# Gate/up blocks: four row-block pairs instead of three by 7 products, all low parts on VectorE

**Trace summary.** How to read it: one execution, slowest core, us unless ns; L and a number is a source line. 1 busy time by engine, 2 the same in 40 slices (tenths; PEclk the granted TensorE clock), 3 DMA queues, 4 the chain that set the end, 5 groups by cost and what they waited for, 6 DMA issues and landing times.

```text
span 2084.4 us, 24295 instructions
## 1 busy us (share of the span) xinstructions
PE 2078.1 (100%) x9454; PEld 1724.9 (83%) x9454; DVE 1607.0 (77%) x1777; ACT 1154.7 (55%) x1402; POOL 77.2 (4%) x87
## 2 busy tenths in 40 slices
PE   9999999999999999999999999999999999999999
PEld 8888888888888888888888888888888888888887
DVE  5466578889888897888566666578889888887887
ACT  6444556555556554646666655466555556554653
POOL 2000000000000000000011001000000000000000
PEclk9999999999999999999999999999999999999999
DMA  9655547666676667655554454447666676667654
GB/s 329 206 174 180 180 146 254 227 202 207 217 240 204 210 213 225 211 191 202 194 185 166 150 191 164 163 162 250 220 204 213 209 235 204 220 210 229 207 193 150
DMA packets 209373, 424.16 MB, mean 203 GB/s; under 512 B 8720, under 2 KB 9328, under 8 KB 209008
## 3 DMA queue, kind: packets, MB, share of 16 engines
q1 hardware_dynamic: 202720, 398.50, 55.4%
q0 software_dynamic: 6544, 24.16, 5.5%
HBM read 399.56 MB, written 2.10 MB: 193 GB/s over the span
## 4 chain that ended last, share of the span: by engine, by line
PE 98%; DVE 1%; ACT 0%; DMA 0%; SPq 0%; issue 0%
PE acc L1586 19%; PE acc L1588 19%; PE acc L1587 19%; PE acc L1445 10%; PE acc L1449 10%; PE acc L1447 10%; PE tr L1588 2%; PE tr L1586 2%; PE tr L1587 2%; PE tr L1493 2%; PE tr L1753 0%; DMA raw<-in_a_w_in_dram 0%; PE tr L1556 0%; PE tr L1727 0%; PE tr L1737 0%; PE tr L1745 0%
## 5 line engine op out<-in xcount | busy, mean ns | idle before, releaser
L729 ACT ACTIVATE w_hi<-raw 128x1024 fp32r<-128x1024 f32 x360 | 367.0, 1052 | 198.5 <-PE acc L1588 185.1
L1136 DVE TENSOR_TENSOR w_lo<-raw,w_hi 128x1024 fp32r<-128x1024 f32 x320 | 379.8, 1220 | 30.1 <-ACT w_hi L729 30.1
L1586 PE MATMUL acc<-w_hi,a_hi 128*128 128x512 f32 x896 | 350.4, 391 | 0.0
L1588 PE MATMUL acc<-w_hi,a_lo 128*128 128x512 f32 x896 | 348.8, 389 | 0.0
L1587 PE MATMUL acc<-w_lo,a_hi 128*128 128x512 f32 x896 | 348.6, 389 | 0.0
L1445 PE MATMUL acc<-w_hi,a_hi 128*128 128x512 f32 x640 | 254.6, 398 | 0.2 <-DVE a_lo L968 0.2
L1449 PE MATMUL acc<-w_hi,a_lo 128*128 128x512 f32 x640 | 249.7, 390 | 0.0
L1447 PE MATMUL acc<-w_lo,a_hi 128*128 128x512 f32 x640 | 249.2, 389 | 0.0
L942 DVE TENSOR_TENSOR w_lo<-raw,w_hi 128x1024 fp32r<-128x1024 f32 x127 | 153.5, 1225 | 118.0 <-ACT w_hi L567 118.0
L718 ACT ACTIVATE s_hi<-raw 128x1536 fp32r<-128x1536 f32 x84 | 124.7, 1484 | 187.5 <-PE acc L1588 187.5
L718 ACT ACTIVATE s_hi<-sums_b 128x1024 fp32r<-128x1024 f32 x168 | 172.7, 1055 | 72.0 <-DVE sums_b L1131 64.6
(11 more groups left out here) (219 smaller groups left out, 3513.7 us busy)
## 6 DMA issues: line engine op xcount, KB each, us to landing
raw<-in_ffn_w_down_dram SPq DMA_DIRECT2D x68, 1024.0 KB, 5.0
raw<-in_ffn_w_gate_dram SPq DMA_DIRECT2D x46, 1024.0 KB, 5.2
raw<-in_ffn_w_up_dram SPq DMA_DIRECT2D x46, 1024.0 KB, 5.1
raw<-in_ffn_w_gate_dram SPq DMA_DIRECT2D x84, 512.0 KB, 4.4
raw<-in_ffn_w_up_dram SPq DMA_DIRECT2D x84, 512.0 KB, 5.5
raw<-in_a_w_in_dram SPq DMA_DIRECT2D x30, 1024.0 KB, 5.3
w_lo<-raw POOLq DMA_DIRECT2D x40, 512.0 KB, 4.4
raw<-in_ffn_w_down_dram SPq DMA_DIRECT2D x40, 512.0 KB, 4.8
```

Of the source, the lines that this page charges most:

```text
L729: nc.scalar.activation(w_hi[:, m % RING, :, :], src, ACT.Copy).then_inc(hi_split, 1)
L1136: nc.vector.tensor_tensor(w_lo[:, m % RING, :, :], raw[:, slot, half * HG:(half + 1) * HG, :], w_hi[:, m % RING, :, :].bitcast(F32), ALU.s ...
L1586: nc.tensor.matmul(bank[:, :], hi, rhs_hi, start=start, stop=False)
L1588: return nc.tensor.matmul(bank[:, :], lo, rhs_hi, start=False, stop=stop)
```

**Timings so far.**

- time, median of 3: 2087.15 us
- the profiled execution: 2086.11 us, its span 2084.4 us
- TensorE matmuls (PE): busy 100% of the span
- VectorE (DVE): busy 77%
- ScalarE (ACT): busy 55%
- DMA: 424.16 MB, mean 203 GB/s
- granted TensorE clock: 1.0 throughout
- chain that ended last: PE 98%, DVE 1%
- accumulating transfers (`w_lo<-raw`): 40 of 512 KB, median 4.4 us to landing

**Computes.**

```python
def swiglu_ffn(x, norm_g, w_gate, w_up, w_down):
    h = rms_norm(x, norm_g)
    return (jax.nn.silu(h @ w_gate) * (h @ w_up)) @ w_down

for layer in range(2):
    x = x + (sgu_mixer(x) if layer == 0 else attention(x))
    x = x + swiglu_ffn(x, ffn_norm[layer], w_gate[layer], w_up[layer], w_down[layer])
```

**Patch.** In the 20 blocks of kind "chunk" (chunks 1 to 10 of both layers) pair 3 moves from plain half groups (`g3`, `u3`) to a fourth 7-product pair `s3`. No item is in `ADDED` any more, so VectorE makes the low parts of all plain half groups that are left (`g4` to `g7`, `u4` to `u7`). Items and loads have a new order, and ScalarE has one of its own. The activations' forms of four pairs have to fit: of each pair three forms stay in `f_hi`/`f_lo`, and the fourth is written over a block of the activations that a pair doesn't read (`in_place`, pairs 0 and 1) or into a small tile (`f4_hi`/`f4_lo`, pairs 2 and 3), by casts of its own. Blocks of other kinds keep their number of pairs.

```diff
-    WINO, WINO_H = 3, 2
+    WINO, WINO_H = 4, 2
...
-              "chunk": items("g3 g4 g5 g6 s0 g7 u7 s1 u3 u4 s2 u5 u6"),
+              "chunk": items("g4 g5 g6 s0 g7 s1 u4 s2 u5 s3 u6 u7"),
...
-             "chunk": loads_of("g3 g4,g5 g6,s0,g7 u7,s1,u3 u4,s2,u5 u6"),
+             "chunk": loads_of("g4 g5,g6 g7,s0,s1,u4 u5,s2,s3,u6 u7"),
...
-    ADDED = {"chunk": items("g5 g6"), "first": [], "down 0": [], "down 1": [], "down middle": []}
+    ADDED = {"chunk": [], "first": [], "down 0": [], "down 1": [], "down middle": []}
+
+
+    ACT_ORDERS = {"chunk": items("g4 g5 g6 g7 s0 s1 u4 s2 u5 s3 u6 u7")}
...
                         else:
-                            hooks = {("g", 6): [lambda: sums(k, 0)], ("u", 7): [lambda: sums(k, 1)],
-                                     ("u", 4): [lambda: sums(k, 2)]}
+                            hooks = {("g", 7): [lambda: sums(k, 1)], ("u", 4): [lambda: sums(k, 2)],
+                                     ("u", 5): [lambda: sums(k, 3)]}
                             if c > c0:
-                                hooks[("g", 4)] = [lambda: gate_sums(c - 1)]
-                                hooks[("g", 5)] = [lambda: hidden(c - 1)]
-                                hooks[("g", 6)].insert(0, lambda: dve.wait_ge(staged, b0 + c - NC))
+                                hooks[("g", 5)] = [lambda: gate_sums(c - 1)]
+                                hooks[("g", 6)] = [lambda: hidden(c - 1), lambda: dve.wait_ge(staged, b0 + c - NC),
+                                                   lambda: sums(k, 0)]
                                 hooks[("s", 0)] = [lambda: hidden_lo(c - 1, c0)]
...
-                    operands = a_hi, a_lo, f_hi, f_lo
+                    def a_form(q, f):
+                        if f < 3:
+                            return f_hi[:, q, f * P:(f + 1) * P], f_lo[:, q, f * P:(f + 1) * P]
+                        if q < 2:
+                            return a_hi[:, HG * q, P:2 * P], a_lo[:, HG * q, P:2 * P]
+                        return f4_hi[:, q - 2, :], f4_lo[:, q - 2, :]
```

More of the change, by code:

```diff
@@ L128, in yoco_kernel @@
         reads = SLOT_READ[layer]
-        reads += [("half group", hg - 6 + 2 * n) for n in range(RAW)]
+        reads += [[("half group", hg - 6 + 2 * n)] for n in range(RAW)]
         for p, (c0, c1) in enumerate(PARTS):
@@ L140, in yoco_kernel @@
                     DOWN_LOAD.setdefault((layer, p), []).append(len(reads) - RAW)
-                    reads += [("half group", hg + 2 * g + 2) for g in range(c1 - c0)]
+                    reads += [[("half group", hg + 2 * g + 2)] for g in range(c1 - c0)]
                     hg += 2 * (c1 - c0)
@@ L162, in yoco_kernel @@
                         LOAD_OF[k, item], BOTH_OF[k, item] = len(reads) - RAW, n_both[slot]
[L163 to L166, removed]
+                    reads.append([("pair", PAIR_OF[k, item[1]] + 1) if item[0] == "s" else
+                                  ("added", HG_OF[k, item]) if item in ADDED[kind(k)] else
+                                  ("half group", HG_OF[k, item] + 1) for item in load])
         assert hg % RING == 0 and len(reads) % RAW == 0
@@ L273, in yoco_kernel @@
             sums_b = sb("sums_b", [P, 4, CH], F32, part)
[L274 to L277, removed]
+            f_hi = sb("f_hi", [P, WINO, 3 * P], F32R, part)
+            f_lo = sb("f_lo", [P, WINO, 3 * P], F32R, part)
+            f4_hi = sb("f4_hi", [P, WINO - 2, P], F32R, part)
+            f4_lo = sb("f4_lo", [P, WINO - 2, P], F32R, part)
+            fh_hi = sb("fh_hi", [P, WINO_H, 3 * P], F32R, part)
+            fh_lo = sb("fh_lo", [P, WINO_H, 3 * P], F32R, part)
         with ExitStack() as part:
@@ L303, in yoco_kernel, with in_place, h_spare @@
         x_banks = [None, acc[2], acc[1], tr]
+        def in_place(rows, first=0):
+            return rows[:, first:first + 4:2, P:2 * P]
+        def h_spare(p):
+            return 0 if p in DOWN_PAIRS else 4 * (PARTS[p][1] - PARTS[p][0])
         def x0_bank(kk):
@@ L390, in slot_free @@
             def slot_free(layer, n):
[L392 to L398, removed]
+                for what, count in SLOT_READ[layer][n - RAW]:
+                    if what == "pair":
+                        sp.wait_ge(s_split, count)
+                    elif what == "added":
+                        sp.wait_ge(lo_added[count % RING], 16 * n_added(count))
+                    else:
+                        sp.wait_ge(lo_split, n_split(count))
             def block_loads(k, w_first, w_second, n):
@@ L728, in plain_hi, with forms_hi_part @@
                 src = raw[:, slot, half * HG:(half + 1) * HG, :]
-                nc.scalar.activation(w_hi[:, m % RING, :, :], src, ACT.Copy).then_inc(hi_split, 1)
+                ins = nc.scalar.activation(w_hi[:, m % RING, :, :], src, ACT.Copy)
                 if m in ADDED_HG:
                     nc.scalar.activation(w_lo[:, m % RING, :, :], src, ACT.Copy, scale=-1.0).then_inc(neg_ready, 1)
-            def forms_hi_part(n, dst):
+                else:
+                    ins.then_inc(hi_split, 1)
+            def forms_hi_part(n, dst, fourth, rest=None):
                 act.wait_ge(forms_ready, n)
-                nc.scalar.activation(dst[:, :, :], sums_b[:, 0:dst.shape[1], :], ACT.Copy).then_inc(forms_hi, 1)
+                pairs_n = dst.shape[1]
+                nc.scalar.activation(dst[:, :, :], sums_b[:, 0:pairs_n, 0:3 * P], ACT.Copy)
+                ins = nc.scalar.activation(fourth, sums_b[:, 0:2, 3 * P:4 * P], ACT.Copy)
+                if rest is not None:
+                    ins = nc.scalar.activation(rest[:, :, :], sums_b[:, 2:pairs_n, 3 * P:4 * P], ACT.Copy)
+                ins.then_inc(forms_hi, 1)
             def feed_forward(layer, norm, last_save, last_lhs):
@@ L757, in block_hi @@
                 def block_hi(k, hooks):
-                    for item in order(k):
+                    for item in ACT_ORDERS.get(kind(k), order(k)):
                         slot, count = in_slot(LOAD_OF[k, item])
@@ L776, in feed_forward @@
                         if c == 0:
-                            hooks = {("g", 5): [lambda: forms_hi_part(FORMS[k], f_hi)], ("u", 3): [last_lhs],
+                            hooks = {("g", 5): [lambda: forms_hi_part(FORMS[k], f_hi, in_place(a_hi), f4_hi)], ("u", 3): [last_lhs],
                                      ("s", 0): [last_save]}
                         elif c > c0:
-                            hooks = {("g", 4): [lambda: read_p1((layer, "chunk", c - 1))], ("g", 5): [lambda: silu(c - 1)],
+                            hooks = {("g", 5): [lambda: read_p1((layer, "chunk", c - 1))], ("g", 6): [lambda: silu(c - 1)],
                                      ("s", 0): [lambda: hidden_hi(c - 1, c0)]}
                         else:
-                            hooks = {("g", 4): [lambda: read_p1((layer, "down", p - 1, 1))]}
+                            hooks = {("g", 5): [lambda: read_p1((layer, "down", p - 1, 1))]}
                         block_hi(k, hooks)
@@ L790, in feed_forward @@
                                   ("u", 2): [lambda: hidden_hi(c1 - 1, c0)],
-                                  ("u", 3): [lambda: forms_hi_part(FORMS[layer, "down", p, 0], fh_hi)]})
+                                  ("u", 3): [lambda: forms_hi_part(FORMS[layer, "down", p, 0], fh_hi, in_place(h_hi))]})
                         block_hi((layer, "down", p, 1), {("g", 3): [lambda: read_p1((layer, "down", p, 0))]})
@@ L808, in feed_forward @@
                     first = {1: [lambda: read_p1(k)], 2: [lambda: silu(c1 - 1)], 3: [lambda: hidden_hi(c1 - 1, c0)]}
-                    middle = {("g", 2): [lambda: forms_hi_part(FORMS[km], fh_hi)]}
+                    middle = {("g", 2): [lambda: forms_hi_part(FORMS[km], fh_hi, in_place(h_hi, h_spare(p)))]}
                     last = {1: [lambda: read_p1(km)]}
@@ L937, in split @@
                     return
-                dve.wait_ge(hi_split, m + 1)
+                dve.wait_ge(hi_split, n_split(m + 1) if isinstance(m, int) else m + (1 - qkv_split))
                 src = raw[:, j // 2 % RAW, (j % 2) * HG:(j % 2 + 1) * HG, :]
@@ L996, in forms_end, with forms_lo_part @@
                 nc.vector.tensor_tensor(s4, a12, s2, ALU.add).then_inc(forms_ready, 1)
-            def forms_lo_part(count, hi, lo):
+            def forms_lo_part(count, hi, lo, fourth_hi, fourth_lo, rest_hi=None, rest_lo=None):
                 dve.wait_ge(forms_hi, count)
-                nc.vector.tensor_tensor(lo[:, :, :], sums_b[:, 0:lo.shape[1], :], hi[:, :, :].bitcast(F32), ALU.subtract)\
-                    .then_inc(forms_lo, 1)
+                pairs_n = lo.shape[1]
+                nc.vector.tensor_tensor(lo[:, :, :], sums_b[:, 0:pairs_n, 0:3 * P], hi[:, :, :].bitcast(F32), ALU.subtract)
+                ins = nc.vector.tensor_tensor(fourth_lo, sums_b[:, 0:2, 3 * P:4 * P], fourth_hi.bitcast(F32), ALU.subtract)
+                if rest_hi is not None:
```

(50 more changed lines are left out.)

**Outcome.** Change in run time: +0.48%.

| | time, median | against before |
|---|---|---|
| before | 2086.99 us (4 runs, 2086.69 to 2087.15) | |
| after | 2096.98 us (4 runs, 2096.73 to 2097.18) | 1.0048, 95% interval [1.0033, 1.0063] |

The account below looks back on a forecast made before the run. The prediction took VectorE, 1.3 to 1.5 us a block above TensorE's 41.75 us, to bound the blocks. 20 us of waits less 13 us saved gave +7 us (+5 at 1.3 us), hence 2093 us, 8 in 10 between 2081 and 2102.

Parts of the forecast that it names:

- The saving on TensorE: In each of the 20 changed blocks 24 matmuls become 21, saving 0.66 us a block, about 13 us in all.
- VectorE's demand: VectorE's work in a changed block rises from 37.3 to 43.8 us, or near 43.2 when short gaps close too.
- the large gaps: VectorE's three large idle times in a block before the change: 0.81, 1.31 and 3.01 us, about 5.1 us.
- The price in waits: TensorE waits for VectorE in 14 later blocks of runs, 1.4 us each, 20 us; first blocks under 1 us a run.
- the sum's +7 and +5 us: Net change of the kernel: 20 us of waits less 13 us saved is +7 us; +5 at 1.3 us a block.
- ScalarE off the path: ScalarE loses two plain casts and two negated ones for one pair, and stays off the path.
- The missing transfers cost nothing before: The dropped accumulating transfers cost the path nothing before the change, since TensorE waited for none.
- The way to 2080 us: Other side: VectorE's lead and overlap cover most of the deficit, half of 13 us stays; faster by over 0.2% had 0.22.

**Why the prediction was right.**

Said were 2093 us, a loss of 6 us; measured were 2096.98 us, a loss of 10. The main cause of these 10 us is that the fourth 7-product pair (two row blocks of weights, for gate and up together, by 7 block products instead of 8) makes VectorE the limit in the 20 changed blocks. Such a block takes VectorE 42.87 us without a gap, TensorE's own work in it is 41.69 us, and before the change the block took 42.4 us. Cutting two VectorE instructions of 1.13 us a block down to a few columns, with everything else kept, brings the changed kernel from 2096.98 to 2075.44 us. The 20 blocks stand in six runs, of 3, 4 and 3 blocks in each layer.

- **The saving on TensorE (said: 0.66 us a block, about 13 us in all).** Right in a block: 42.37 to 42.41 us became 41.69 us wherever VectorE had room. Over the kernel only 11.2 us came against the kernel before when those two instructions were cut (2086.66 to 2075.44), and 11.6 when two low parts a block were made by transfers again (2087.32 to 2075.71). Some 1.6 us went in a place that the prediction didn't name: in layer 2's first, unchanged block TensorE waits once for a plain low part, with matmuls starting 1.72 us apart instead of 0.23. There the forms of four pairs of activations instead of three are made on VectorE, one of its instructions growing to 128x2048 and 2.29 us. The wait is in every kernel with four pairs. But layer 1's first block has the same instruction and no such wait, and the forms were not tried alone, so that cause is not shown.
- **VectorE's demand (said: 43.8 us from the large gaps alone, near 43.2 with the short ones).** Right in kind, 0.3 us too high at the least: 42.87 us. A pair costs 6.53 us as said, and instructions that no longer wait overlap a little with the one before: two plain low parts (`w_lo`) start 1.13 us apart, though one lasts 1.22. The Trainium skill, "VectorE: DVE Perf Modes", section "The TRN2 errata — SBUF-src ops pay a fixed extra latency per instruction", gives (N + 151)/0.96 ns for a float32 add of two tensors, an estimate of 1224 ns for N = 1024 and 691 ns for 512; the trace agrees for one instruction (1220 and 692 ns), but VectorE's block is shorter than a sum of such durations, since instructions of 1220 ns start 1.13 us apart.
- **The price in waits (said: 14 later blocks x 1.4 = 20 us in full, and under 1 us in each first block of the six runs, where VectorE has a lead).** Right in size, and partly by luck: 21.3 us by the difference to the kernel with two low parts by transfers. A later block paid 42.87 - 41.69 = 1.18 us instead of 1.4, 16.5 us in all. The rest, 4.8 us, falls on the first blocks, and there the step was wrong in four runs of six: by the distances of matmul starts a first block lost only 0.2 us in the first run of each layer, but 1.4 us, more than a later one, in the second and third (5.9 us in all; the difference to the other kernel also has small waits of that kernel in it). The sum of the prediction left the first blocks out, though its text had named them, and this miss nearly made up for the blocks' price that was too high. That 2093 us was said and 2097 measured is 1.3 us more in waits (21.3 for 20) and about 2 us less in savings (11.2 to 11.6 for 13), 1.6 of them in layer 2's first block; the rest is that the sum's +7 and +5 us were rounded to +6.
- **ScalarE off the path (said).** Right: the changed kernel with two low parts a block by transfers, which gives ScalarE two negated copies a block more, was 21 us faster. It comes close at one place: with pair 3's last two low parts cut away, VectorE waited 1.10 us a block for ScalarE's casts, and the kernel took 2086.02 us instead of 2075.
- **The missing transfers cost nothing before (said).** Shown: the old kernel with all low parts on VectorE took 2087.14 us against 2087.32. Together with the fourth pair they decide: with one 512 KB transfer a block put back, in place of one of VectorE's low parts, the changed kernel took 2076.17 us.
- **The way to 2080 us (said: a VectorE lead at the start of a run and the overlap of instructions cover most of the deficit).** Both exist and both were too small: the overlap is worth 0.3 us a block against the estimate, and a lead shows only in the first run of each layer, where the first block lost 0.2 us and the next one already 1.1 to 1.2.

**What to carry to other kernels.**

When work moves off the busiest engine by an algorithm with fewer products, sum what the algorithm adds to the next engine in the same stage, from start-to-start distances in the timeline, and compare the two sums block by block; VectorE's share of 77% over the span said nothing about a stage where it was near 88% (131.39 of 150 us). Two engines within 3% of each other (here 42.87 and 41.69 us a block) need little to tip: here one instruction of 1.13 us a block, given to a transfer, turned 10 us of loss into 10 us of gain. Free the work where the engine doesn't stand right behind a third one, or part of it turns into waiting for that one.

**What the runs showed of the hardware that was not expected.**

- A wait of TensorE costs more than its marked time. After it the next matmul also starts late, 0.34 us behind the first instead of 0.227, and waits under about 0.16 us (0.39 less 0.227) are hidden under the matmul before. Of the 22.1 us more that were lost between starts of matmuls the view of waits showed some 11, and the page still said 99% busy. The Trainium skill, "Trainium Kernel Development and Optimization", section "Performance Expectations", says that matmul busy time is a bad metric because matmuls are pipelined, and names the busy share of weight loads as a good one. The traces agree: from 550 to 700 us the weight loads' share went from 83.0% before to 79.8% after and to 82.7% with two transfers, TensorE's from 100% to 98.5% and 99.9%.
- With two VectorE instructions of 128x1024 in a row that don't depend on each other, the distance of starts was 1.13 to 1.14 us; with a wait of one for the other it was 1.24 us.
- The granted clock stayed at its full level (1.0, 2.4 GHz) in all kernels; waits of up to 1.5 us didn't lower it.
